# Relative bias products moved behind the first query-key projection, at the begin of a two-block model

## The edit

The bias products move behind the first query-key projection of pair 0. Eleven zero products over the whole array (128 x 128, 512 columns, bank 4) stand ahead of that projection, and the six zero products on half of the array (64 columns, bank 7) are dropped, with the wait for the zero tile, which TensorE has already waited for at its begin. On VectorE the copy of the bias rows moves behind the split of the value unit.

```diff
         def pe_rel_bias():
 
             nc.tensor.wait_ge(early_loaded, 32)
-            nc.tensor.wait_ge(zero_ready, 1)
             for n in range(4):
                 last = nc.tensor.matmul(psum[0:HEADS, 4 + n, :], rel_tab[0:BUCKETS + 1, :],
                                         hot[0:BUCKETS + 1, n * 512:(n + 1) * 512], start=True, stop=True)
             last.then_inc(rel_ready, 1)
-            for _ in range(6):
-                nc.tensor.matmul(psum[HD:P, 7, :], zero[:, 0:HD], zero[:, 0:512], start=True, stop=True)
...
+            pe_warm(11, 4)
+            project_qk(0, 0, fresh=True)
             pe_rel_bias()
-            project_qk(0, 0, fresh=True)
             project_qk(0, 1)
             project_v(0, 0)
             project_v(0, 1)
...
             split(0, 1)
+            split(0, DIL_V)
             v.wait_ge(rel_ready, 1)
             v.tensor_copy(rel_rows[0:HEADS, :].rearrange("p (b n) -> p b n", b=4),
                           psum[0:HEADS, 4:8, :]).then_inc(rel_copied, 1)
-            split(0, DIL_V)
             split(0, 2)
```

## The program it belongs to

```python
def rel_bias(table, dist):
    return jnp.moveaxis(table[rel_bucket(dist)], -1, 0).astype(jnp.float32)

def dilated_group(q, k, v, table, window, dilation):
    ...
    bias = rel_bias(table, steps * dilation)
    logits = jnp.einsum('bhrnqd,bhrnkd->bhrnqk', qs, kb).astype(jnp.float32) * ATTN_SCALE + bias[:, None, None]
    p, lse = masked_softmax(logits, mask)
    o = jnp.einsum('bhrnqk,bhrnkd->bhrnqd', p.astype(v.dtype), vb)
    ...

def mixer_dilated(x, w_in, w_out, table):
    proj = x @ w_in
    ...
    return merge_heads(o.astype(x.dtype)) @ w_out
```

## Baseline

| | before |
|---|---|
| median of 3 runs | 1990.88 us (1987.49 to 1991.73) |
| profiled execution, own time | 1990.02 us |
| its span in the trace | 1988.4 us |
| TensorE busy | 1939.0 us (98%) |
| VectorE busy | 1422.6 us (72%) |
| ScalarE busy | 1005.6 us (51%) |
| share of TensorE in the chain that ended last | 80% |

### One profiled run, no edit

One profiled execution on the slowest core, in us unless ns is written; L12 is line 12 of the kernel. 1 busy time (PEld: TensorE's weight loads), 2 busy tenths in 40 slices (PEclk: granted clock), 3 DMA queues, 4 the chain that ended last, 5 costly groups with the idle time before them and its releaser, 6 DMA issues.

```text
span 1988.4 us, 35322 instructions
## 1 busy us (share of the span) xinstructions
PE 1939.0 (98%) x14608; PEld 1666.3 (84%) x14608; DVE 1422.6 (72%) x2082; ACT 1005.6 (51%) x1181; POOL 38.1 (2%) x58
## 2 busy tenths in 40 slices
PE   9999999999999999999999999999999999999998
PEld 7999977777996777788899877888888899778887
DVE  5656556788887778777865877777777756857776
ACT  4444446576675667644452725444544443535443
POOL 1000000000000000000000010000000000100000
PEclk9999999999999999999999999999999999999999
DMA  7555516788233679555554113555445554104552
GB/s 266 174 172 167 186 72 234 274 319 336 93 133 131 240 281 356 205 191 190 190 191 168 45 66 126 191 190 190 168 184 190 187 191 149 65 10 180 184 184 109
DMA packets 41573, 356.78 MB, mean 179 GB/s; under 512 B 4831, under 2 KB 4975, under 8 KB 7631
## 3 DMA queue, kind: packets, MB, share of 16 engines
q1 hardware_dynamic: 38720, 341.83, 46.6%
q0 software_dynamic: 2736, 13.27, 2.4%
HBM read 353.90 MB, written 1.18 MB: 179 GB/s over the span
## 4 chain that ended last, share of the span: by engine, by line
PE 80%; DVE 9%; ACT 6%; DMA 3%; issue 1%; DVEq 1%; SPq 0%; ACTq 0%; POOL 0%; POOLq 0%
PE psum L487 16%; PE psum L488 15%; PE psum L489 15%; PE psum L960 14%; PE psum L962 7%; DVE ring_lo L501 2%; DMA ring<-moe_w 2%; PE psum L3032 2%; DVE ring_lo L1194 2%; ACT ring_hi L1189 1%; ACT ring_hi L495 1%; PE psum L1482 1%; PE psum L2719 1%; PE psum L787 0%; PE psum L1806 0%
## 5 line engine op out<-in xcount | busy, mean ns | idle before, releaser
L960 PE MATMUL psum<-xT_both,ring_hi 128*128 128x512 f32 x1344 | 475.4, 395 | 1.6 <-DVE xT_both L558 1.6
L501 DVE TENSOR_TENSOR ring_lo<-ring,ring_hi 128x3072 fp32r<-128x3072 f32 (+1 forms) x118 | 391.8, 3320 | 76.2 <-ACT ring_hi L495 75.7
L962 PE MATMUL psum<-xT_both,ring_lo 128*128 128x256 f32 x1344 | 377.7, 281 | 0.0
L495 ACT CAST ring_hi<-ring 128x3072 fp32r<-128x3072 f32 (+1 forms) x118 | 321.0, 2722 | 73.0 <-DMA ring<-mix_w 72.5
L960 PEld LDWEIGHTS psum<-xT_both,ring_hi 128*128 128x128 f32 x1344 | 252.5, 188 | 60.4 <-issue 2.5
L489 PE MATMUL psum<-xT_both,ring_lo 128*128 128x256 f32 x960 | 269.8, 281 | 0.0
L962 PEld LDWEIGHTS psum<-xT_both,ring_lo 128*128 128x128 f32 x1344 | 254.6, 189 | 3.1
L1194 DVE TENSOR_TENSOR ring_lo<-ring,ring_hi 128x2048 fp32r<-128x2048 f32 x86 | 196.0, 2288 | 46.2 <-ACT ring_hi L1189 46.2
L1012 ACT COPY scratch<-psum 128x512 f32<-128x512 f32 x84 | 49.3, 587 | 276.1 <-PE psum L962 275.9
L489 PEld LDWEIGHTS psum<-xT_both,ring_lo 128*128 128x128 f32 x960 | 180.3, 188 | 0.0
L1189 ACT CAST ring_hi<-ring 128x2048 fp32r<-128x2048 f32 x86 | 162.8, 1904 | 21.4 <-DMA ring<-moe_w 21.3
(11 more groups left out here) (511 smaller groups left out, 3727.1 us busy)
## 6 DMA issues: line engine op xcount, KB each, us to landing
ring<-ff_w SPq DMA_DIRECT2D x88, 1536.0 KB, 6.3
ring<-moe_w SPq DMA_DIRECT2D x94, 1024.0 KB, 6.8
ring<-mix_w SPq DMA_DIRECT2D x20, 1536.0 KB, 6.4
ring<-dil_qk SPq DMA_DIRECT2D x23, 1024.0 KB, 5.0
ring<-proj_w SPq DMA_DIRECT2D x16, 1024.0 KB, 5.0
ring<-dil_v SPq DMA_DIRECT2D x8, 1536.0 KB, 6.2
ring<-sb_w SPq DMA_DIRECT2D x8, 1536.0 KB, 7.8
rowv<-row_vectors POOLq DMA_DIRECT2D x4, 1024.0 KB, 6.2
```

The costliest lines, as they stand in the source:

```text
L495: nc.scalar.copy(ring_hi[:, s, 0:floats], ring[:, s, 0:floats]).then_inc(high_ready, 1)
L501: nc.vector.tensor_tensor(ring_lo[:, s, 0:floats], ring[:, s, 0:floats], ring_hi[:, s, 0:floats].bitcast(F32), ALU.subtract).then_inc(low_ ...
L960: nc.tensor.matmul(psum[:, bank, :].rearrange("p (w n) -> p w n", w=2), ring_hi[:, s, cols], xT_both[:, :, k, :], start=(k == 0), stop=False)
L962: last = nc.tensor.matmul(psum[:, bank, 0:SEQ], ring_lo[:, s, cols], xT_hi[:, k, :], start=False, stop=(k == KC - 1))
```

## Timing with the edit

| | before | after |
|---|---|---|
| median | 1990.88 us (1987.12 to 1994.32, 17 runs) | 1995.79 us (1993.51 to 1999.21, 17 runs) |
| profiled execution, own time | 1990.02 us | 1995.97 us |
| its span | 1988.4 us | 1994.3 us |
| TensorE busy | 1939.0 us (98%) | 1940.8 us (97%) |

The account below looks back on a forecast made before the run. The prediction took TensorE's chain as the bound: the second projection 1.1 to 1.4 us later, plus another 1 to 1.5 us at half clock, about 2 us more than 1990.88 us. Predicted 1992.8 us, range 1989.0 to 1996.0.

Parts of the forecast that it names:

- The order itself: Start of TensorE: first projection near 12.8 us, bias products behind it, second projection at 22.0 to 22.3 us, 1.1 to 1.4 us later.
- the 2.4 us won ahead of the first projection: First query-key projection on TensorE: starts near 12.8 us instead of 15.20 us, as VectorE's first low parts are ready then.
- the half clock: TensorE behind the moved bias products: the second projection would bear the half clock, for another 1 to 1.5 us.
- costs nothing: VectorE's bias-row copy: some 5.7 us later behind a 3.4 us split, but wanted only near 43 us, so no cost.
- inside the 0.2% band: Whole kernel: about 2 us more, of 1990.88 us; chance of within 0.2% 0.82.
- shift by the same amount: Everything behind the second projection: TensorE's chain with few waits, so it shifts by the same amount as the start.

## Looking back

### Why the prediction was right in the order and wrong in the size

**The measured outcome and its main cause.** The changed kernel takes 1995.79 us against 1990.88 us, ratio 1.0027 [1.0021, 1.0033], about 5.4 us more. The main cause, as far as the runs show it, is real work on TensorE at half clock (1.2 instead of 2.4 GHz). The narrow bias products (33 rows, 16 columns) used to run in a wait, with zero products behind them. Now they stand between the first and the second projection, and their rows are copied later, which can lengthen a later wait. The clock falls under these products or in the waits, and then stays low on real work. In the first trace of the changed kernel that cost 2.73 of the 5.72 us by which the first pair of heads was late near 60 us; in the second trace it cost about 4.6 of 6.48 us. With the four products spread over the first projection and the wait ahead of it filled with zero products, and all else as changed, the clock was full in the trace from 8.6 to 100 us, and the kernel took only 1.0012 [1.0003, 1.0021] of the time before, some 2.4 us more. Three of the 5.4 us were gone, though the spread products took 0.8 us longer on TensorE than the block. How much of this is the clock is not sharp: the two intervals touch at 1.0021, and the edit both spreads and fills.

**The order itself: right.** The prediction had the first projection start at 12.8 us and the second 1.1 to 1.4 us later than before, since the 2.4 us won ahead of the first projection are spent on 3.4 to 3.8 us of bias products behind it. Measured: 12.93 us, and 22.39 us instead of 21.05 us (the prediction took 20.9 us), 1.34 us later. VectorE's split for the second projection was done at 18.7 us, so the 2.3 us that the first projection gained could at no point reach the second one whole.

**The clock: right in size behind the bias products, without a price elsewhere.** The prediction gave the half clock 1 to 1.5 us, behind the bias products alone. It fell there in four of the six traces with the products in one block behind the first projection, and stayed full there in the two others. In three of the four, all of them variants of the changed kernel, the scores came 1.45 to 1.69 us later than in the first trace of the changed kernel, about as forecast. In the second trace of the changed kernel it was some 3.1 us, and the clock also fell in the idle wait ahead of the first projection, 11.2 to 13.3 us, which the prediction left empty without a price: that projection took 7.47 us instead of 5.92 us. With 1.4 us for the order and 0.3 us for a later start of the first projection this gives the 6.42 us by which the scores were late. In the first trace the clock fell in neither place, but 30 us later behind a wait of 2.81 us, for 2.73 us. The Trainium skill says in "TensorE: Matmul & The Clock Gate", Part 1, that the same kernel warms up at another point from run to run; the two traces of the changed kernel agree, with the clock at 1.00 and at 0.53 in the same stretch, 13 to 16 us.

**The later bias rows: "costs nothing" was wrong.** The prediction said that the rows are wanted only near 43 us, so that a later copy costs nothing. But their bands now move when the values of the second pair of heads are loaded: in the first trace the bands were issued at 29.94 us instead of 24.82 us, the value transfer took 9.26 us instead of 7.71 us, and TensorE's wait grew from 1.27 us to 2.81 us. With the later copy alone, and TensorE's order as before, the kernel took 1.0026 [1.0014, 1.0037] of before, 5.2 us more and as slow as with the whole change. Its trace shows the same path: a transfer of 8.43 us, a wait of 1.99 us and the clock down behind it, 2.2 us in all; the rest of its lateness there is a slow start that the edit doesn't touch. With the copy put back and TensorE's order as changed, the kernel took 1.0016 [1.0006, 1.0026], 3.2 us more. So each half costs by itself, and the two do not add up: where TensorE is late at the scores, the transfer is hidden. With the bias products spread, putting the copy back changed nothing that can be told (1.0010 [0.9999, 1.0021] against 1.0012 [1.0003, 1.0021]).

**The sum.** About 2 us were forecast and about 5 us measured, so "inside the 0.2% band" was wrong, though the range, 1989.0 to 1996.0 us, holds the 1995.79 us. The 2 us are near what TensorE's order costs alone (1.0016 [1.0006, 1.0026], 3.2 us). Two steps failed. The later copy was put at nothing, and alone it measured 5.2 us; in the first trace it shows as 1.55 us of transfer and 2.73 us of half clock behind the longer wait, so that what came behind did not "shift by the same amount". And the half clock was priced behind the bias products alone, while in the second trace the empty wait ahead of the first projection cost 1.55 us and the fall behind the products 3.1 us instead of 1 to 1.5 us.

**What stays open.** How the 5.4 us divide between the two halves is not settled: one trace of the changed kernel lost its time by the longer wait, the other at the begin, and how often each happens can't be told from two traces. The later copy alone measured more, 2.8 us at the least by its interval, than the 2.2 us that its trace shows. Eleven zero products put into the later wait of the changed kernel kept the clock full there in the trace, and the first pair was only 2.74 us late near 60 us, but the timed kernel was 1.0030 [1.0019, 1.0041] of before, with no gain; this speaks against that wait as the usual loss. Four of the ten traces, this one and that of the spread products among them, lost another 2.0 to 2.7 us in waits for expert weights (11.2 to 16.7 us on ScalarE between 400 and 500 us, against 3.3 to 4.8 us in the other six), and no run shows why. Moving the load of the row vectors behind the bands, with both halves of the change left in, gave 1.0013 [1.0001, 1.0025], as good as spreading the products; with the copy put back as well it was 1.0021 [1.0010, 1.0033]. These intervals overlap, so less traffic and a full clock can't be told apart by their times. What is left with the products spread, about 2 us, was not tested by itself; the two traces with them spread were 1.15 and 3.05 us late near 60 us, at full clock throughout to there.

### What to carry to other kernels

Here work that fills little of the array was cheaper in a wait, with zero products behind it, than between two streams of real products, even though the move opened the first stream sooner: price what the next stage waits for, and price the low-activity work at its place, and each empty wait, with the half clock on whatever follows. Small work that must stand in the stream may be better mixed into it than set in a block: here that, with the wait ahead filled, gave back three of 5.4 us. A row that is wanted late can still do harm early, if its transfer then runs beside one that is wanted at once; test such a move alone before it is put at nothing.

### What the runs showed of the hardware that was not expected

TensorE's granted clock in a stretch can differ between two executions of one program: 1.00 and 0.53 in 13 to 16 us, 1.00 and 0.50 in 26 to 30 us in the two traces of the changed kernel. The clock fell under the bias products while the profile had TensorE 100% busy (3.60 of 3.60 us at 0.64 from 22.4 to 26 us in the second trace), so the busy share of the profile does not tell that the clock will hold. The Trainium skill, "TensorE: Matmul & The Clock Gate", Part 1, says that the clock is set by how busy the engine has been recently; by these rows an engine that the profile has as fully busy, with a 33 x 16 product, can still lose its clock.

The value transfer of 1536 KB took from 6.2 to 9.26 us from issue to landing. In the three traces where it was issued 6.9 to 7.0 us behind the first band it took 8.0 to 9.26 us; in the four where it was 10 us or more, 6.90 to 7.77 us; in the three between, at 7.9 to 8.5 us, 6.2, 7.60 and 8.06 us. So the distance alone does not set it.
